# Two attention stages of a one-core transformer kernel: bias and first keys in pieces, and rows of 1 / sum one pair later

**Trace summary.** The page is one execution under the profiler, slowest core; times in us unless marked ns, Lnnn a source line. Parts: engine busy times, 40 slices in busy tenths (PEclk is TensorE's granted clock), DMA queues, the critical chain, the costliest instruction groups (busy, mean ns, idle before and its releaser), DMA issues. The chain is left out here.

```text
span 4729.2 us, 62656 instructions
## 1 busy us (share of the span) xinstructions
PE 4326.1 (91%) x22613; PEld 2638.9 (56%) x22613; DVE 2494.7 (53%) x5856; ACT 1385.0 (29%) x2851; POOL 770.1 (16%) x767
## 2 busy tenths in 40 slices
PE   7799999999968999979799999999948889989998
PEld 6466666666633333335365454545437768777775
DVE  4543434343442232336478999999946555542222
ACT  1133333333310111113267110100136667650000
POOL 0001010101014555532131000000011121000001
PEclk9799999999978999989899999999969989999999
DMA  9655555555507676756564444444553142123221
GB/s 295 218 185 150 187 148 190 145 192 143 187 29 282 228 270 239 265 204 208 156 167 127 125 114 133 115 117 114 161 150 86 50 103 70 46 97 112 89 89 62
DMA packets 688757, 714.58 MB, mean 151 GB/s; under 512 B 195464, under 2 KB 539744, under 8 KB 674400
## 3 DMA queue, kind: packets, MB, share of 16 engines
q1 hardware_dynamic: 594352, 498.10, 35.3%
q0 software_dynamic: 63024, 191.60, 11.7%
q10 hardware_dynamic: 31104, 21.24, 1.4%
HBM read 770.69 MB, written 135.09 MB: 192 GB/s over the span
## 5 line engine op out<-in xcount | busy, mean ns | idle before, releaser
L1937 PE MATMUL l_unit<-l_xT,l_w 128*128 128x512 f32 x2048 | 909.7, 594 | 29.0 <-DMA l_xT<-mid_xn3T 29.0
L1937 PEld LDWEIGHTS l_unit<-l_xT,l_w 128*128 128x128 f32 x2048 | 387.5, 190 | 465.6 <-issue 457.6
L2035 DVE TENSOR_SCALAR_CACHE_REDUCE l_work<-l_score,l_trial 128x384 bf16<-128x384 f32 (+1 forms) x434 | 617.2, 1475 | 8.9
L417 PE MATMUL f_ring<-f_win,f_hT 128*128 128x512 f32 x1024 | 464.0, 609 | 14.3 <-issue 8.5
L1319 PE MATMUL e_ph<-e_gateup,e_rowsT 128*64 128x512 f32 x1536 | 343.7, 600 | 5.2 <-DVE e_rowsT L1479 5.2
L417 PEld LDWEIGHTS f_ring<-f_win,f_hT 128*128 128x128 f32 x1024 | 195.3, 195 | 254.6 <-issue 242.2
L2370 DVE CUSTOM_DVE_ANT_0 sparse_scores<-sparse_s,sparse_pen 128x512 f32<-128x512 f32 (+3 forms) x320 | 182.7, 608 | 159.8 <-PE sparse_s L124 140.0
L2479 PE MATMUL o_branch<-o_y,w_branches 128*128 128x128 f32 x2048 | 233.5, 277 | 13.5 <-DMA o_gates<-mid_gzT 13.5
L2479 PEld LDWEIGHTS o_branch<-o_y,w_branches 128*128 128x128 f32 x2048 | 233.3, 194 | 20.4 <-issue 20.4
L2491 PE MATMUL o_out<-w_last,o_merged 128*128 128x512 f32 x512 | 225.5, 599 | 5.2 <-POOL o_merged L2461 5.2
L525 PE MATMUL f_ring<-f_wout,f_trio 128*128 128x512 f32 x512 | 226.4, 601 | 1.4 <-DVE f_trio L898 1.4
(11 more groups left out here) (384 smaller groups left out, 6940.1 us busy)
## 6 DMA issues: line engine op xcount, KB each, us to landing
f_win<-in_w_in SPq DMA_DIRECT2D x64, 2048.0 KB, 8.1
l_w<-in_w_in SPq DMA_DIRECT2D x144, 512.0 KB, 4.1
f_win<-in_w_in SPq DMA_DIRECT2D x128, 256.0 KB, 5.0
f_wout<-in_w_ada SPq DMA_DIRECT2D x24, 1024.0 KB, 12.0
mid_ys<-e_out SPq DMA_DIRECT2D x48, 512.0 KB, 3.8
f_win<-in_w_in SPq DMA_DIRECT2D x16, 1024.0 KB, 6.9
mid_gzT<-l_out SPq DMA_DIRECT2D x64, 256.0 KB, 4.0
o_gates<-mid_gzT SPq DMA_DIRECT2D x16, 1024.0 KB, 8.3
```

The source lines that it names most:

```text
L417: mm = nc.tensor.matmul(to[:, :], hT[:, k, :], w[:, k, :], start=(k == 0), stop=(k == KD - 1))
L1937: mm = nc.tensor.matmul(pu[n % 2][:, :], w[:, n % WB, k, :], xT[:, t % 2, k, :], start=(k == 0), stop=(k == KD - 1))
L2035: V.tensor_scalar(unread, score(b), at_least(b), None, op, ALU.add, accum_out=count[:, b:b + 1])
```

**Timings so far.**

- median of 3 runs: 4731.66 us (4728.71 to 4732.94)
- profiled execution: 4731.05 us, span 4729.2 us, granted clock 0.95
- TensorE (PE) busy: 4326.1 us, 91%
- VectorE (DVE) busy: 2494.7 us, 53%
- ScalarE (ACT) busy: 1385.0 us, 29%
- banded attention: from 3440.6 us (first transfer issued) to about 3780 us
- sparse attention: from there to about 4345 us

**Computes.**

```python
def chunked_relpos_attention(q, k, v, rel_bias):
    B, S, H, d = q.shape
    n_chunks = S // CHUNK
    pad = N_LEFT_CHUNKS * CHUNK
    k_pad = jnp.pad(k, ((0, 0), (pad, 0), (0, 0), (0, 0)))
    v_pad = jnp.pad(v, ((0, 0), (pad, 0), (0, 0), (0, 0)))
    i = jnp.arange(CHUNK)[:, None]
    j = jnp.arange(BAND)[None, :]
    dist = pad + i - j
    bias = rel_bias.astype(jnp.float32)[:, jnp.clip(dist, -REL_CLIP, REL_CLIP) + REL_CLIP]
    scale = d ** -0.5

    def one_chunk(c):
        start = c * CHUNK
        qc = lax.dynamic_slice_in_dim(q, start, CHUNK, axis=1)
        kc = lax.dynamic_slice_in_dim(k_pad, start, BAND, axis=1)
        vc = lax.dynamic_slice_in_dim(v_pad, start, BAND, axis=1)
        s = jnp.einsum('bqhd,bkhd->bhqk', qc, kc).astype(jnp.float32) * scale + bias[None]
        valid = (start - pad + j) >= 0
        s = jnp.where(valid[None, None], s, NEG)
        p = jax.nn.softmax(s, axis=-1).astype(v.dtype)
        return jnp.einsum('bhqk,bkhd->bqhd', p, vc)

    out = lax.map(one_chunk, jnp.arange(n_chunks))
    return out.transpose(1, 0, 2, 3, 4).reshape(B, S, H * d)

def dsa_sparse_attention(q, k, v, iq, ik, iw):
    B, S, H, d = q.shape
    top_k = min(TOPK_MAX, S // 4)
    n_blocks = S // Q_BLOCK
    key_chunk = jnp.arange(S) // CHUNK
    scale = d ** -0.5
    gather = jax.vmap(lambda a, idx: a[idx])

    def one_block(blk):
        start = blk * Q_BLOCK
        qb = lax.dynamic_slice_in_dim(q, start, Q_BLOCK, axis=1)
        iqb = lax.dynamic_slice_in_dim(iq, start, Q_BLOCK, axis=1)
        iwb = lax.dynamic_slice_in_dim(iw, start, Q_BLOCK, axis=1)
        q_chunk = (start + jnp.arange(Q_BLOCK)) // CHUNK
        logits = jax.nn.relu(jnp.einsum('bqhd,bsd->bqhs', iqb, ik))
        score = jnp.einsum('bqhs,bqh->bqs', logits, iwb).astype(jnp.float32)
        adm = key_chunk[None, :] <= q_chunk[:, None]
        score = jnp.where(adm[None], score, -jnp.inf)
        _, idx = lax.top_k(score, top_k)
        sel_valid = (idx // CHUNK) <= q_chunk[None, :, None]
        ks = gather(k, idx)
        vs = gather(v, idx)
        s = jnp.einsum('bqhd,bqkd->bqhk', qb, ks).astype(jnp.float32) * scale
        s = jnp.where(sel_valid[:, :, None, :], s, NEG)
        p = jax.nn.softmax(s, axis=-1).astype(v.dtype)
        return jnp.einsum('bqhk,bqkd->bqhd', p, vs)

    out = lax.map(one_block, jnp.arange(n_blocks))
    return out.transpose(1, 0, 2, 3, 4).reshape(B, S, H * d)

...
        qa = qa.reshape(B, S, A_HEADS, A_HEAD_DIM)
        ka = ka.reshape(B, S, A_HEADS, A_HEAD_DIM)
        va = va.reshape(B, S, A_HEADS, A_HEAD_DIM)
        ya = chunked_relpos_attention(qa, ka, va, rel_bias[layer]) * jax.nn.silu(ga)
        qb = partial_rope(qb.reshape(B, S, B_HEADS, B_HEAD_DIM), ROT_DIM_B)
        kb = partial_rope(kb[:, :, None, :], ROT_DIM_B)[:, :, 0]
        iq = partial_rope(iq.reshape(B, S, IDX_HEADS, IDX_DIM), ROT_DIM_IDX)
        ik = partial_rope(ik[:, :, None, :], ROT_DIM_IDX)[:, :, 0]
        iw = iw * (IDX_HEADS ** -0.5 * IDX_DIM ** -0.5)
        yb = dsa_sparse_attention(qb, kb, vb, iq, ik, iw) * jax.nn.silu(gb)
...
```

**Patch.** In banded attention the bias comes in four transfers of two heads each, over ScalarE's queue, each with a semaphore of its own; the band mask is added to two heads at a time, just ahead of that pair's row maxima. The first 512 keys of all heads come in four transfers (4 heads and one copy each) where there were sixteen, and the first block's scores wait for each head's keys by themselves. The values of the later groups are issued inside the blocks, one group in each of the first three, where they were issued together at the start. In both attentions the rows of 1 / sum of a block are transposed behind the next block's first two transposed chunks, and no longer ahead of the last value products of their own block; the gate product, the gated output and its store move behind the next block's row maxima of the second pair (the last block is as before). The three banks are still taken in turn, in the new order.

```diff
--- before.py
+++ after.py
@@ -2092,24 +2092,21 @@
 
         return first[i] + 2 * (p * len(WIDTHS[i]) + c) + m
 
-    def block_of(n):
-
-        return max(i for i in range(NB) if first[i] <= n)
+
+    TURNS = []
+    for i, p in STEPS:
+        for c in range(len(WIDTHS[i])):
+            TURNS += [("chunk", turned(i, p, c, 0)), ("chunk", turned(i, p, c, 1))]
+            if i and p == c == 0:
+                TURNS.append(("rows", i - 1))
+    TURNS.append(("rows", NB - 1))
+    PLACE = {what: e for e, what in enumerate(TURNS)}
 
     def t_bank(n):
-
-        return (n + block_of(n)) % TB
+        return PLACE["chunk", n] % TB
 
     def row_bank(i):
-        return (first[i + 1] + i) % TB
-
-    def t_bank_user(e):
-
-        for i in range(NB):
-            if e < first[i + 1] + i:
-                return e - i, None
-            if e == first[i + 1] + i:
-                return None, i
+        return PLACE["rows", i] % TB
 
     with ExitStack() as x:
         sb = lambda n, s, d=F32: x.enter_context(nc.sbuf_tensor(f"{name}_{n}", s, d))
@@ -2143,6 +2140,9 @@
         q_loaded, pen_loaded, gate_loaded, stored = ([sem(f"{n}_{u}") for u in range(2)] for n in ("q_loaded", "pen_loaded", "gate_loaded", "stored"))
         raw_loaded = [sem(f"raw_loaded_{u}") for u in range(RAW)]
         v_loaded = [sem(f"v_loaded_{n}") for n in range(4)]
+        first_keys = [sem(f"first_keys_{n}") for n in range(2)]
+        first_ready, first_free = sem("first_keys_ready"), sem("first_keys_free")
+        bias_loaded = [sem(f"bias_loaded_{p}") for p in range(PAIRS)]
         yT = g.yaT if banded else g.ybT
 
         def k_prep(i):
@@ -2160,7 +2160,11 @@
                 def load_k(grp, h):
                     n = KH * grp + h
                     if n >= RAW:
-                        sp.wait_ge(raw_free, n - RAW + 1)
+                        m = n - RAW
+                        if m < KH:
+                            sp.wait_ge(first_free, m + 1)
+                        else:
+                            sp.wait_ge(raw_free, m - KH + 1)
                     for part in range(2):
                         sp.dma_start(raw[part * HD:(part + 1) * HD, n % RAW, :],
                                      src[h * HD:(h + 1) * HD, pad + grp * PIECE:pad + (grp + 1) * PIECE]).then_inc(raw_loaded[n % RAW], 16)
@@ -2184,18 +2188,23 @@
                     sp.dma_start(gate[:, u, :, :], (g.sgaT if banded else g.sgbT).rearrange("(c p) t -> p c t", p=P)[:, :, cols]).then_inc(gate_loaded[u], 16)
 
                 load_q(0)
-                for h in range(KH):
-                    load_k(0, h)
                 if banded:
-                    toeplitz = bass.AP(tensor=g.rel_rows.tensor, offset=P - 1, ap=[[NH * (BAND + P) - 1, P], [BAND + P, NH], [1, BAND]])
-                    sp.dma_start(bias[:], toeplitz).then_inc(const, 16)
+                    for n in range(2):
+                        for part in range(2):
+                            sp.dma_start(raw[part * HD:(part + 1) * HD, 4 * n:4 * n + 4, :],
+                                         src.rearrange("(h d) t -> d h t", d=HD)[:, 4 * n:4 * n + 4, pad:pad + PIECE]).then_inc(first_keys[n], 16)
+                else:
+                    load_k(0, 0)
                 load_v(0)
                 load_q(1)
-                for grp in range(1, 4):
-                    load_v(grp)
+                if not banded:
+                    for grp in range(1, 4):
+                        load_v(grp)
                 for i in range(NB):
                     for grp, h in k_prep(i):
                         load_k(grp, h)
+                    if banded and i < 3:
+                        load_v(i + 1)
                     if i + 2 < NB:
                         load_q(i + 2)
                 if not banded:
@@ -2223,8 +2232,10 @@
                     n = piece(i, h, c)
                     if h == 0 and c == 0:
                         pe.wait_ge(q_ready, i + 1)
-                        if i % 4 == 0:
-                            pe.wait_ge(k_ready, KH * (i // 4 + 1))
+                        if i % 4 == 0 and i:
+                            pe.wait_ge(k_ready, KH * (i // 4))
+                    if i == 0 and c == 0 and h < KH:
+                        pe.wait_ge(first_ready, h + 1)
                     if n >= SB:
                         pe.wait_ge(s_read, n - SB + 1)
                     w = WIDTHS[i][c]
@@ -2236,15 +2247,12 @@
                 def free_bank(e):
 
                     if e >= TB:
-                        n, i = t_bank_user(e - TB)
-                        if i is None:
-                            pe.wait_ge(pt_read, n + 1)
-                        else:
-                            pe.wait_ge(rows_read, i + 1)
+                        kind, n = TURNS[e - TB]
+                        pe.wait_ge(pt_read if kind == "chunk" else rows_read, n + 1)
 
                 def inverse_rows(i):
                     pe.wait_ge(inverse, i + 1)
-                    free_bank(first[i + 1] + i)
+                    free_bank(PLACE["rows", i])
                     for p in range(PAIRS):
                         mm = nc.tensor.transpose(bt[row_bank(i)][:, p * P:(p + 1) * P], wide[:, p * P:(p + 1) * P], g.square[:, C_ID, :])
                     mm.then_inc(rows_done, 1)
@@ -2253,7 +2261,7 @@
                     n, h = turned(i, p, c, m), 2 * p + m
                     if c == 0:
                         pe.wait_ge(p_ready, NH * i + h + 1)
-                    free_bank(n + i)
+                    free_bank(PLACE["chunk", n])
                     for k in range(WIDTHS[i][c] // P):
                         mm = nc.tensor.transpose(bt[t_bank(n)][:, k * P:(k + 1) * P], Pb[:, h % PB, c * 512 + k * P:c * 512 + (k + 1) * P], g.square[:, C_ID, :])
                     mm.then_inc(tp, 1)
@@ -2291,11 +2299,13 @@
                     for c in range(nch):
                         turn(i, p, c, 0)
                         turn(i, p, c, 1)
+                        if i and p == c == 0:
+                            inverse_rows(i - 1)
                         for n in later[2 * c:2 * c + 2] if c + 1 < nch else later[2 * c:]:
                             scores(ni, 2 * np_ + 1, n)
                         if c:
                             values(i, p, c - 1)
-                    if p == PAIRS - 1:
+                    if (i, p) == STEPS[-1]:
                         inverse_rows(i)
                     values(i, p, nch - 1)
 
@@ -2303,9 +2313,15 @@
             def _(act):
                 if banded:
                     act.dma_start(band[:], g.c_band[:, :]).then_inc(const, 16)
+                    for p in range(PAIRS):
+                        toeplitz = bass.AP(tensor=g.rel_rows.tensor, offset=2 * p * (BAND + P) + P - 1, ap=[[NH * (BAND + P) - 1, P], [BAND + P, 2], [1, BAND]])
+                        act.dma_start(bias[:, 2 * p:2 * p + 2, :], toeplitz).then_inc(bias_loaded[p], 16)
                 def split_k(grp, h):
                     n = KH * grp + h
-                    act.wait_ge(raw_loaded[n % RAW], 32 * (n // RAW + 1))
+                    if banded and grp == 0:
+                        act.wait_ge(first_keys[h // 4], 32)
+                    else:
+                        act.wait_ge(raw_loaded[n % RAW], 32 * (n // RAW + (0 if banded else 1)))
                     nc.scalar.activation(kk[:, h, grp * PIECE:(grp + 1) * PIECE].bitcast(F32R), raw[:, n % RAW, :], ACT.Copy).then_inc(k_head, 1)
 
                 def probs(i, h):
@@ -2340,9 +2356,9 @@
                             probs(ahead[0], 2 * ahead[1] + 1)
                     for grp, h in k_prep(i)[p - 1:p] if p else ():
                         split_k(grp, h)
-                    if p == PAIRS - 1:
-                        act.wait_ge(y_ready, i + 1)
-                        act.dma_start(yT.rearrange("(c p) t -> p c t", p=P)[:, :, i * P:(i + 1) * P], y[:, i % 2, :, :]).then_inc(stored[i % 2], 16)
+                    for n in [i - 1] * (i > 0 and p == 0) + [i] * ((i, p) == STEPS[-1]):
+                        act.wait_ge(y_ready, n + 1)
+                        act.dma_start(yT.rearrange("(c p) t -> p c t", p=P)[:, :, n * P:(n + 1) * P], y[:, n % 2, :, :]).then_inc(stored[n % 2], 16)
                 for u in range(2):
                     act.wait_ge(stored[u], 16 * (NB // 2))
 
@@ -2353,8 +2369,8 @@
                     n = KH * grp + h
                     part = kk[HD:P, h, grp * PIECE:(grp + 1) * PIECE]
                     v.wait_ge(k_head, n + 1)
-                    rest(V, part, raw[HD:P, n % RAW, :], part).then_inc(raw_free, 1)
-                    v.drain().then_inc(k_ready, 1)
+                    rest(V, part, raw[HD:P, n % RAW, :], part).then_inc(raw_free if grp else first_free, 1)
+                    v.drain().then_inc(k_ready if grp else first_ready, 1)
 
                 def rowmax(i, h):
                     if h == 0 and not banded:
@@ -2380,33 +2396,45 @@
                     v.drain()
```

(44 more changed lines are left out.)

**Estimate beforehand.** The prediction took transfers to set the pace at banded attention's start, and TensorE's waits for widened inverses to cost time at block boundaries. Its terms, 6 + 11 + 7 - 7 = 17 us gained, gave 4714 us, range 4702 to 4725.

**Effect.** The kernel needs nearly the same time, 0.28% less.

| | before | after |
|---|---|---|
| median of 20 runs | 4731.22 us (4724.87 to 4735.34) | 4718.23 us (4710.86 to 4722.9) |
| profiled execution: span, granted clock | 4729.2 us, 0.95 | 4713.3 us, 0.951 |
| banded attention (first transfer issued, to sparse attention's) | 3440.57 to 3783.17: 342.6 us | 3436.71 to 3766.90: 330.2 us |
| sparse attention (from there to the output stage's first load) | to 4251.83: 468.7 us | to 4235.79: 468.9 us |

The change makes the kernel 13.0 us faster: the ratio is 0.9972, 95% interval [0.9965, 0.9979]. In the two traces 12.4 us of it lie in banded attention; sparse attention takes the same time. The stages ahead are not touched, and the 3.9 us by which banded attention starts earlier in this one trace are scatter between executions: over the six kernels traced here, whose earlier stages are the same, the start lies between 3436.71 and 3445.54 us.

What follows compares the result with a forecast made beforehand.

Steps and rivals of the forecast that it cites:

- Boundaries of banded attention: At block boundaries of banded attention, 11 us gained of TensorE's 18.9 us of waits for the widened inverses.
- Sparse attention: Sparse attention: 7 us gained of 9.5 us of boundary waits, some 6 to 9 us lost in eight blocks, taken as 7.
- the reading of the three banks: In sparse blocks of three or four chunks, third-chunk transposes begin about 1.2 us later, in eight blocks 6 to 9 us lost.
- The start: Start of banded attention: transfers set the pace, and smaller bias and key pieces gain 6 us.
- the prediction's reading of the values: Start of banded attention: the first value product needs the values, after 6.9 MB at 267 GB/s, to about 3466.5 us.
- The strongest way to the other side: Banded boundaries give almost nothing, the start gives 3 us, the sparse bank wait costs 14 us: 4736 us.
- Its third part: In the case that ends at 4736 us, the start of banded attention gives 3 us.

**Why the prediction was right, and where it was wrong.**

The prediction was 4714 us, in a range from 4702 to 4725, and the kernel took 4718.23 us, 13.0 us less than before, where 17 had been forecast. The main cause of the gain is the later place of the rows of 1 / sum at the block boundaries of banded attention. TensorE had waited 18.9 us there for the widened inverse sums, which it transposes into those rows, since it needed them at the end of a block, right behind the last exponential; behind the next block's first transposes they are ready, and the wait is 0.0. With the rows moved and the start of the stage left as it was, the kernel took 4718.16 us, as with the whole change (ratio to before 0.9976 [0.9966, 0.9986], and 0.9972 for the whole change), and banded attention 331.0 us in place of 342.6. The forecast of 17 was a sum of four terms: 11 for these boundaries, 7 gained and 7 lost in sparse attention, and 6 for the start of banded attention. The last did not come, and the sum was off by only 4, since the boundaries gave a little more. Without the start it would have been 4720.7 us, which lies in the range as well: the range is wide enough that the total says little about that term.

**Boundaries of banded attention: 11 us forecast, 11.6 measured** with the rows alone moved, 1.2 of them before the end of block 0, ahead of the first boundary; with the whole change 12.4 us lie behind block 0. That the wait would go but not all of it come back as time was the right reading. In the trace with the rows alone moved, 18.5 of the 18.9 us of wait were gone, but TensorE waited 17.0 us for copied chunks where it had waited 10.4, 20.1 for score banks (16.7 before) and 15.7 for probabilities (13.6 before). These 12.1 us leave 6.4 of the wait, a little over half of the gain. The other part is TensorE's busy time in the stage, which the forecast had not counted: it fell from 261.6 to 256.1 us, 3.7 of that in the transposes of the inverse sums, the rest not traced to a cause. So the mechanism was right, and that the size came out so near is in part luck. Nor is the gain even. Of the 18.9 us, 13.0 were waited at the first four boundaries; blocks 5 to 10 gained nothing (125.4 us before, 125.7 with the whole change, both at a mean granted clock of 0.95), and blocks 12 to 14, at full clock before and after, went from 17.3 to 16.2 us each.

**Sparse attention: 7 us gained and 7 lost forecast; 6.2 gained and 6.4 lost measured.** The gain lies in the short blocks, up to block 8. In two other traces with the rows in this place, one with the start left as it was and one with the bias transfers behind the keys, the stage gained 4.5 and 4.9 us and lost 6.4 and 6.3. The loss lies in the blocks of three or four chunks (a chunk is 512 keys): three PSUM banks serve in turn, the rows now take the one that the third chunk's transposes want next, and VectorE read it only behind two whole row maxima. The trace after has exactly eight such waits, 6.7 us in all, for the product of rows and gate. All of these blocks ran at full clock before and after. With that product moved between the two row maxima the waits were gone, sparse attention took 460.1 us in place of 468.9, and the kernel 4708.65 us. So the reading of the three banks was right in mechanism and count, and its 7 us lie near the 6.7 of wait; TensorE's wait for copied chunks fell by 2.6 us more with it.

**The start: 6 us forecast, nothing measured. This is the step that failed.** The prediction took the arrival of the values, after 6.9 MB at 267 GB/s, as the last thing that the first value product waits for, and so put that product at about 26 us from the stage's start, where it had come at 31.1. (By its own figures that is 5.2 us earlier and not 6.) It also took the whole stage to get shorter by as much. The product came at 29.7 us, and the end of block 0 did not move (48.2 us in both traces). With the start's changes alone the kernel took 4732.49 us, ratio 1.0004 [0.9994, 1.0014], and banded attention was 3.5 us longer than before in its trace. Two things were missed:

- The bias on another queue is issued at once, and its transfers then run beside the keys'. The transfers were already the limit, 0.97 busy before and 1.01 after, so what the bias gains, the keys lose: a key transfer of 512 KB takes 17.2 us from issue to landing (median), and ScalarE's first key split, which copies a head's keys into the form that the scores take, starts at 19.8 us where it had been 7.6. Of these 12.2 us the bias makes 7.9; the other 4.3 remain with the keys first, when the split still waits for four heads' keys where it had waited for one head's. The Trainium skill, "DMA: Bandwidth & Descriptors", section "Issuing engines are not separate DMA queues", says that transfers issued by different engines run on the same 16 DMA engines and interleave. The trace agrees: with the bias issued behind the keys on one queue the same 512 KB take 9.6 us, and the split starts at 11.9 us.
- ScalarE works in program order, and it splits the keys of all eight heads ahead of the first exponential. The second half of the keys came at 24.4 us, their four splits took 2.2 us and a table load 1.3, so the first exponential ran at 27.9 us, 4.0 us behind the first maximum. The first value product, at 29.7 us, did not wait for the values. The prediction followed the data that the first head needs, and not the order in which one engine asks for it.

The run with the bias behind the keys shows that the order of arrival is what took the gain. Only the queue and the place of the bias transfers were changed, the first value product came at 26.8 us and then did wait for the values, 2.9 us, block 0 ended 6.2 us earlier, and the kernel took 4707.91 us. So about 6 us is what the smaller pieces gave with the keys first, where the prediction's reading of the values holds, and not with the bias beside the keys.

That block 0 did not end even 1.4 us earlier, although its first value product did, is read from the traces only. The key splits and the four bias sums of 1.49 us now stand between the row maxima of the block, where one sum of 5.49 us used to stand ahead of them; one key split, 0.69 us elsewhere, took 2.62 us there. On the other side a wait of 6.4 us in block 0 is gone, in which ScalarE had waited for the next keys behind 3 MB of values. These were not tried apart, and which of them held the end of the block stays open.

**The strongest way to the other side** named a slower kernel at 4736 us, with 14 us lost to the wait for the rows' bank in sparse attention and banded boundaries that give nothing. Neither happened: that wait was 6.7 us and the boundaries gave 11.6. Its third part, a start of 3 us, was nearer to the truth than the forecast's 6, and still too much.

**What to carry to other kernels.**

When transfers fill a stretch, as at 256 to 267 GB/s here, moving one to a second queue does not bring the whole sooner: it changes what arrives first. Here the first use of the keys came 7.9 us later with the bias beside them. Write down which bytes each engine asks for first, in its own program order, and issue them in that order on one queue.

When a result moves later in a ring of buffers, look at who takes its buffer next and what its reader does before reading it. Here 0.69 us of work placed behind two row maxima cost about 7 us over the eight long blocks, all that the move had gained in that stage; placed between the maxima, it left sparse attention at 460.1 us in place of 468.7 before.

When a change moves waits, compare stretches that ran at the same granted clock. One block of banded attention got 3.9 us shorter here, but it had run at a clock of 0.83 before and at full clock after; its neighbours, at full clock in both, gained 1.1 us each.

**What the runs showed of the hardware.**

- VectorE's part of a key split (64 partitions x 512, both inputs in SBUF) took 0.69 us alone and 2.62 us (from 3468.30) beside a GpSimd subtraction of 2.61 us that had begun at 3467.77; it ended 0.5 us behind that one. The Trainium skill, "SBUF — State Buffer", section "Who interferes with whom", says that a VectorE instruction with two SBUF inputs contends with a GpSimd instruction that reads SBUF. The trace agrees. Two lines of the timeline after, the first a merged pair of splits, of which the second is the one of 2.62 us:

```profile
3467.11 3.81 DVE L120 TENSOR_TENSOR banded_k<-banded_k_raw,banded_k 64x512 fp32r<-64x512 f32 x2
...
3467.77 2.61 POOL L120 TENSOR_TENSOR banded_q_rest<-banded_q,banded_q_head 128x1024 fp32r<-128x1024 f32 x1
```

- The transfers of the start of banded attention moved 256 to 267 GB/s at a busy share of 0.97 to 1.01 in three kernels: the one before, the one after, and the one with the bias behind the keys. The bias was on SyncE's queue in two of them and on ScalarE's in one, and in one transfer or four.
- The 156 matmuls and transposes recorded for a block of banded attention were 19.04 us busy at a granted clock of 0.83 (block 11 before) and 16.52 at 1.00 (block 12 before).
